# Another order of the first 32 weight chunks of an encoder block on eight cores: gated units between two value chunks and the keys

## The edit

The order of the first 32 chunks becomes: two value chunks, the sixteen of the gated units, four of the queries, the four of the keys, the other two value chunks, the other four of the queries. The side work moves with it: convolution beside the keys, attention from chunk 38 instead of 22. The eight gate chunks that were unsplit are split like the others. The sum of the squares of x goes from GpSimd to VectorE, the rotary gains from VectorE to GpSimd, and the mean square of the core's own tokens is taken early, by itself. The last quarters of x are loaded after the loads of chunks 34 and 35, and the extra slots of the ring are open at other chunks.

```diff
 def plan_order():
-    order = [("k", 0, 0), ("v", 0, 0), ("k", 0, 1), ("v", 0, 1), ("k", 0, 2), ("k", 0, 3), ("v", 0, 2), ("v", 0, 3)]
-    order += [("q", n, q) for n in range(2) for q in range(DQ)]
+    order = [("v", 0, 0), ("v", 0, 1)]
     order += [("glu", n, q) for n in range(DQ) for q in range(DQ)]
+    order += [("q", 0, q) for q in range(DQ)]
+    order += [("k", 0, q) for q in range(DQ)]
+    order += [("v", 0, 2), ("v", 0, 3)]
+    order += [("q", 1, q) for q in range(DQ)]
     order += [("gate", n, q) for n in range(N_GATE) for q in range(DQ)]
...
-PLAIN = (43, 45, 47, 49, 51, 53, 55, 57)
...
-XT_LOAD_AFTER = {1: 1, 7: 2, 11: 3}
-KV_AT = (None, 1, 5, 7)
-K_AT = 9
-CONV_AT = (43, 45, 47, 49, 51, 53, 55, 57)
-SCORES_AT = 22
+XT_LOAD_AFTER = {0: 1, 34: 2, 35: 3}
+KV_AT = {0: (4,), 1: (5, 6, 7), 26: (8, 9, 10, 11), 27: (12, 13, 14, 15)}
+K_AT = 29
+CONV_AT = {22: (0, 1), 23: (2,), 26: (3,), 27: (4,), 28: (5,), 40: (7,)}
+K_CHAIN_CONV = 6
+SCORES_AT = 38
...
-UNSPLIT = (*PLAIN, *(first(r) + q for r in range(ROUNDS) for first in (val_chunk, down_chunk) for q in range(DQ)))
+UNSPLIT = [first(r) + q for r in range(ROUNDS) for first in (val_chunk, down_chunk) for q in range(DQ)]
...
 def plan_slots():
     return ([(-1, N_CHUNKS)] * N_RING
-            + [(-1, 12), (-1, 15)]
-            + [(36, N_CHUNKS)]
-            + [(16, 32)]
-            + [(24, 78)]
+            + [(-1, 31)]
+            + [(20, N_CHUNKS)]
+            + [(2, K_END - 1)]
+            + [(2, V_END - 1)]
+            + [(36, 78)]
             + [(71, N_CHUNKS - 14)]
             + [(V_END - 1, N_CHUNKS)] * 2
-            + [(V_END - 1, 41)]
-            + [(36, N_CHUNKS)]
-            + [(42, N_CHUNKS)] * 2
+            + [(C_OF["v", 0, 2], 41)]
+            + [(52, N_CHUNKS)]
+            + [(58, N_CHUNKS)] * 2
             + [(OUT_C - 1, G_FIN_C - 1)])
...
             def load_xt(n):
                 if n >= 2:
-                    sp.wait_ge(chunk_used, C_OF["v", 0, n - 2] + 1)
+                    sp.wait_ge(chunk_used, C_OF["k", 0, n - 2] + 1)
                 sp.dma_start(kv_x[n % 2][:, :, :],
                              xt_all[:, KQ * n:KQ * n + KQ, :]).then_inc(xt_loaded[n], 16)
...
             def kv_low_of(k):
...
                 dve.scalar_tensor_tensor(out=kv_low[b][:, kk, :], in0=kv_x[b][:, kk, :], scalar=col("g_mix", k),
                                          in1=kv_high[b][:, kk, :].bitcast(F32), op0=ALU.mult,
                                          op1=ALU.subtract).then_inc(kv_low_ready, 1)
+                if k == 0:
+                    dve.tensor_copy(x_acc[:, :], x_sq[:, 0, :]).then_inc(x_accumulated, 1)
+                else:
+                    dve.wait_ge(x_accumulated, k)
+                    dve.tensor_tensor(x_acc[:, :], x_acc[:, :], x_sq[:, k % 3, :], ALU.add).then_inc(x_accumulated, 1)
```

More of the change, by code:

```diff
@@ L109 @@
 X_LOADS = 2
-PLAIN = (43, 45, 47, 49, 51, 53, 55, 57)
-PLAIN_END = PLAIN[-1] + 1
 COL = {}
@@ L122 @@
 N_COLS = _at
-XT_LOAD_AFTER = {1: 1, 7: 2, 11: 3}
-LOC_LOAD_AFTER = 3
-KV_AT = (None, 1, 5, 7)
-LOC_AT = 3
-MIX_COPY_AT = 8
-ROPE_GAIN_AT = 4
-K_AT = 9
[L132 to L140, removed]
-CONV_AT = (43, 45, 47, 49, 51, 53, 55, 57)
[L142 to L151, removed]
-SCORES_AT = 22
+XT_LOAD_AFTER = {0: 1, 34: 2, 35: 3}
+KV_AT = {0: (4,), 1: (5, 6, 7), 26: (8, 9, 10, 11), 27: (12, 13, 14, 15)}
+LOC_TOTAL_AT = 4
+LOC_MS_AT = 5
+K_RAW_AT = 28
+K_AT = 29
+V_STORE_AT = 31
+TURN_K_AT = 32
+KT_STORE_AT = 35
+GLU_DVE_AT = (7, 11, 15, 19)
+GLU_SIGMOID_AT = (11, 19)
+GLU_PRODUCT_AT = (12, 20)
+TURN_C_AT = (13, 20)
+C_STORE_AT = (15, 22)
+CONV_AT = {22: (0, 1), 23: (2,), 26: (3,), 27: (4,), 28: (5,), 40: (7,)}
+K_CHAIN_CONV = 6
+CONV_BIAS_AT = (28, 43)
+Q_DVE_AT = (22, 34)
+Q_ROPE_AT = 35
+TURN_Q_AT = 35
+QT_STORE_AT = 37
+BQK_LOAD_AT = 10
+GATE_LOAD_AT = (30, 47)
+SCORES_AT = 38
 MAX_AT = SCORES_AT + 4
@@ L207 @@
 QT_BANK = (6, 7)
-C_BANK = (2, 3)
-GLU_BANK = (2, 3, 0, 1)
+C_BANK = (2, 2)
+GLU_BANK = (0, 1, 0, 1)
+Q_BANK = (3, 1)
 G_FIN_C = gate_chunk(ROUNDS - 3)
@@ L225, in plan_slots @@
     return ([(-1, N_CHUNKS)] * N_RING
-            + [(-1, 12), (-1, 15)]
-            + [(36, N_CHUNKS)]
-            + [(16, 32)]
-            + [(24, 78)]
+            + [(-1, 31)]
[3 more added lines that the diff above has]
+            + [(36, 78)]
             + [(71, N_CHUNKS - 14)]
             + [(V_END - 1, N_CHUNKS)] * 2
-            + [(V_END - 1, 41)]
-            + [(36, N_CHUNKS)]
-            + [(42, N_CHUNKS)] * 2
+            + [(C_OF["v", 0, 2], 41)]
+            + [(52, N_CHUNKS)]
+            + [(58, N_CHUNKS)] * 2
             + [(OUT_C - 1, G_FIN_C - 1)])
 ATT_SLOT = N_RING
[L239 to L242, removed]
+GLU_SLOT = ATT_SLOT + 1
+LOC_X_SLOT = GLU_SLOT + 1
+LOC_XG_SLOT = LOC_X_SLOT + 1
+BIAS_SLOT = LOC_XG_SLOT + 1
 NEAR_SLOT = BIAS_SLOT + 1
@@ L273 @@
 NEAR_FREE = max(c for c in range(N_CHUNKS) if RING_SLOT[c] == NEAR_SLOT) + 1
-EARLY_FREE = max(c for c in range(MIX_C) if RING_SLOT[c] == EARLY_SLOT) + 1
-X_FREE = max(c for c in range(MIX_C) if RING_SLOT[c] == X_SLOT) + 1
 ATT_FREE = max(c for c in range(MIX_C) if RING_SLOT[c] == ATT_SLOT) + 1
@@ L324, in build @@
         r_gates = (r_kv, r_kv + 8 * KB)
-        slot_at = ([r_ring + s * CHUNK * 4 for s in range(N_RING)] + [r_att, r_x, r_x, r_k, r_bias, r_cn]
+        slot_at = ([r_ring + s * CHUNK * 4 for s in range(N_RING)] + [r_att, r_x, r_k, r_v, r_bias, r_cn]
                    + [r_kv_slot, r_kv_slot + 8 * KB, r_gates[1]] + [r_kt, r_v, r_att, r_k])
+        assert len(slot_at) == len(plan_slots())
         w_raw = [at(f"w_raw{s}", [CHUNK], F32, o) for s, o in enumerate(slot_at)]
@@ L352, in build @@
         loc_xg = at("loc_xg", [KD, LOC], F32, r_v)
-        mix_plain = at("mix_plain", [KD, MIX], F32, r_cn + KC * LOC * 4)
         loc_low = at("loc_low", [KD, LOC], F32R, r_loc + KD * LOC * 4)
@@ L367, in build @@
         v_tok = at("v_tok", [TT, ATTN_KV], F32, r_v)
-        conv_prod = at("conv_prod", [MIX // 2, CONV_K], F32, r_rope_k)
+        conv_prod = at("conv_prod", [MIX // 2, CONV_K], F32, r_cn + KC * LOC * 4)
         f_gate = at("f_gate", [WIDE], F32, r_loc)
@@ L472, in build @@
         loc_squared = sem("loc_squared")
-        mix_copied = sem("mix_copied")
         x_squared = sem("x_squared")
@@ L476, in build @@
         loc_folded = sem("loc_folded")
+        loc_totalled = sem("loc_totalled")
+        loc_ms_ready = sem("loc_ms_ready")
+        loc_rstd_ready = sem("loc_rstd_ready")
         x_totalled = sem("x_totalled")
@@ L588, in load @@
                     sp.wait_ge(c_turned, 2)
-                elif s == EARLY_SLOT:
-                    sp.wait_ge(kt_stored, KV_HEADS)
+                elif s == LOC_X_SLOT:
+                    sp.wait_ge(loc_scaled, KQ)
+                    sp.wait_ge(loc_squared, KQ)
+                elif s == LOC_XG_SLOT:
+                    sp.wait_ge(loc_high_ready, KQ)
+                    sp.wait_ge(loc_low_ready, KQ)
                 elif s == BIAS_SLOT:
@@ L593, in load @@
                 elif s == NEAR_SLOT:
-                    sp.wait_ge(chunk_used, PLAIN_END)
                     sp.wait_ge(c_low_ready, 2)
-                elif KV_SLOT <= s < KT_SLOT:
+                elif s == GATE_SLOT:
+                    sp.wait_ge(chunk_used, C_OF["v", 0, 2] + 1)
+                elif KV_SLOT <= s < GATE_SLOT:
                     sp.wait_ge(chunk_used, V_END)
@@ L625, in _ @@
                     load_xt(XT_LOAD_AFTER[c])
-                if c == LOC_LOAD_AFTER:
+                if c == 1:
                     for part in range(KQ):
@@ L682, in root @@
                 return pool.tensor_tensor(out, ms, neg_half[0:rows, :].to_broadcast([rows, n]), ALU.pow)
[L686 to L697, removed]
             pool.wait_ge(gain_loaded, 16)
@@ L710, in _ @@
                                    ALU.add).then_inc(loc_folded, 1)
-            accumulate(2)
-            accumulate(3)
+            pool.wait_ge(attn_par_loaded, 16 * 4)
+            k_gain = qkg[:, 1, :].rearrange("p (j two) -> p two j", two=2)
+            for n, (angle, which) in enumerate(((0, 0), (1, 1), (1, 0), (0, 1))):
+                pool.tensor_tensor(rope_k[:, n, :, :], rope_cs[:, angle, :, :],
+                                   k_gain[:, which, :].unsqueeze(1).to_broadcast([P, TT, HALF]),
+                                   ALU.mult).then_inc(k_rope_gained, 1)
+            gain = qkg[0:MIX, 0, :].rearrange("p (j two) -> p two j", two=2)
+            for n, (angle, which) in enumerate(((0, 0), (1, 1), (1, 0), (0, 1))):
+                pool.tensor_tensor(rope_q[0:MIX, n, :], rope_lc[0:MIX, angle, :], gain[:, which, :],
+                                   ALU.mult).then_inc(rope_gained, 1)
+            pool.wait_ge(loc_ms_ready, 1)
+            root(x_rstd[0:LOC, TT:TT + 1], x_ms[0:LOC, TT:TT + 1]).then_inc(loc_rstd_ready, 1)
             pool.wait_ge(meansq_ready, 1)
```

(108 more changed lines are left out.)

6 lines of the change are left out of this document (removed).

## The computation

```python
h = rmsnorm(x, norm_mix_g)                       # x: (1, 512, 2048), float32
z = h @ w_in + b_in                              # q 1024 | k 512 | v 512 | units 2048 | gates 4096
q, k, v, cv, gates = split(z)
q = rope(rmsnorm(q)); k = rope(rmsnorm(k))       # 8 query heads, 4 key heads of 128
a = attention(q, k, v) @ w_attn_o                # over all 512 positions
u, ug = split(cv)
c = depthwise_conv31(u * sigmoid(ug)) + conv_dw_b
c = silu(layernorm(c)) @ w_conv_o
g_a, g_c = split(sigmoid(gates))
x = x + (g_a * a + g_c * c) @ w_out
h2 = rmsnorm(x, norm_ffn_g)
gt, val = split(h2 @ w_ffn_up)                   # 2 x 5632
x = x + (silu(depthwise_conv3(gt)) * val) @ w_ffn_down
y = rmsnorm(x, norm_final_g)
```

## Where the time went without the edit

| | before |
|---|---|
| time, median of 2 runs | 787.23 us (786.03 to 788.43) |
| profiled execution | 785.19 us |
| its span, slowest core | 783.4 us (cores: 777.2 to 783.4) |
| granted TensorE clock, by core | 0.964 to 0.975 |
| PE busy | 690.6 us (88%) |
| VectorE busy | 461.5 us (59%) |
| ScalarE busy | 362.5 us (46%) |
| GpSimd busy | 46.9 us (6%) |
| DMA | 248.97 MB, mean 318 GB/s |

### One profiled run, no edit

The page is one execution under the profiler, slowest core; times in us unless marked ns, Lnnn a source line. Parts: engine busy times, 40 slices in busy tenths (PEclk is TensorE's granted clock), DMA queues, the critical chain, the costliest instruction groups (busy, mean ns, idle before and its releaser), DMA issues.

```text
span 783.4 us, 7637 instructions; the slowest of 8 cores (777.2 to 783.4 us)
## 1 busy us (share of the span) xinstructions
PE 690.6 (88%) x2970; PEld 376.7 (48%) x2970; DVE 461.5 (59%) x488; ACT 362.5 (46%) x434; POOL 46.9 (6%) x46
## 2 busy tenths in 40 slices
PE   5998999799999889999999999895969696967965
PEld 4886866465554346555664344342424233333421
DVE  5785296887699998899976425242423324143402
ACT  5653476578871439866764404322222314043203
POOL 3653200000000000000000000000000000000000
PEclk9998999899999999999999999998989898989999
DMA  9999269999799999999999999999999999999993
GB/s 260 299 329 326 95 198 305 344 344 348 263 315 335 340 346 338 337 329 340 343 339 343 342 339 338 342 338 339 342 338 342 341 338 345 339 338 338 342 333 124
DMA packets 36314, 248.97 MB, mean 318 GB/s; under 512 B 4301, under 2 KB 5135, under 8 KB 6671
## 3 DMA queue, kind: packets, MB, share of 16 engines
q1 hardware_dynamic: 35026, 244.60, 92.5%
q10 hardware_dynamic: 1252, 3.87, 1.8%
HBM read 247.93 MB, written 0.52 MB: 317 GB/s over the span
## 4 chain that ended last, share of the span: by engine, by line
PE 37%; DMA 23%; DVE 19%; issue 14%; ACT 4%; SPq 1%; POOL 1%; POOLq 0%; ACTq 0%; DVEq 0%
DMA w_raw<-w_down_dram 18%; DVE w_low L1130 10%; PE bank L1528 7%; PE bank L1509 6%; PE bank L1511 6%; PE bank L1510 6%; PE bank L1543 4%; PE bank L1545 3%; PE bank L1544 3%; DMA g_fin<-g_final_dram 3%; DVE conv_prod L1219 2%; DVE c_near L1221 2%; ACT w_high L765 2%; DMA kv_x<-xt_all_dram 1%; SPq L613 1%
## 5 line engine op out<-in xcount | busy, mean ns | idle before, releaser
L1130 DVE TENSOR_TENSOR w_low<-w_raw,w_high 128x2048 fp32r<-128x2048 f32 x130 | 295.0, 2286 | 144.8 <-ACT w_high L765 144.0
L765 ACT ACTIVATE w_high<-w_raw 128x2048 fp32r<-128x2048 f32 x130 | 246.6, 1911 | 143.6 <-DMA w_raw<-w_up_dram 91.8
L1509 PE MATMUL bank<-w_high,h_high 128*66 128x512 f32 x176 | 75.5, 429 | 34.7 <-DVE w_low L1130 34.7
L1528 PE MATMUL bank<-w_raw,f_u 128*64 128x512 f32 x344 | 82.2, 602 | 20.1 <-DMA w_raw<-w_down_dram 19.9
L1509 PE MATMUL bank<-w_high,loc_high 128*66 128x512 f32 (+1 forms) x192 | 79.2, 412 | 10.4 <-DVE w_low L1130 10.4
L1528 PE MATMUL bank<-w_raw,h_plain 128*64 128x512 f32 x352 | 80.4, 598 | 0.0
L1510 PE MATMUL bank<-w_low,loc_high 128*66 128x512 f32 (+1 forms) x192 | 76.4, 398 | 0.0
L1511 PE MATMUL bank<-w_high,loc_low 128*66 128x512 f32 (+1 forms) x192 | 76.4, 398 | 0.0
L1510 PE MATMUL bank<-w_low,h_high 128*66 128x512 f32 x176 | 74.9, 426 | 0.0
L1511 PE MATMUL bank<-w_high,h_low 128*66 128x512 f32 x176 | 74.1, 421 | 0.0
L1432 DVE TENSOR_SCALAR f_sum<-f_near,par 128x64 f32<-128x64 f32 x44 | 10.8, 310 | 97.5 <-ACT f_near L1051 97.5
(11 more groups left out here) (191 smaller groups left out, 777.1 us busy)
## 6 DMA issues: line engine op xcount, KB each, us to landing
w_raw<-w_up_dram SPq DMA_DIRECT2D x88, 1024.0 KB, 33.0
w_raw<-w_in_dram SPq DMA_DIRECT2D x63, 1024.0 KB, 15.1
w_raw<-w_down_dram SPq DMA_DIRECT2D x43, 1024.0 KB, 33.1
w_raw<-w_out_dram SPq DMA_DIRECT2D x16, 1024.0 KB, 10.5
w_raw<-w_attn_o_dram SPq DMA_DIRECT2D x8, 1024.0 KB, 16.1
w_raw<-w_conv_o_dram SPq DMA_DIRECT2D x8, 1024.0 KB, 9.3
kv_x<-xt_all_dram SPq DMA_DIRECT2D x3, 1024.0 KB, 14.1
gates<-b_in_dram ACTq DMA_DIRECT2D x2, 528.0 KB
```

The source lines that it names most:

```text
L765: act.activation(high, w_raw[s][:, :], ACT.Copy).then_inc(high_split, 1)
L1130: dve.tensor_tensor(low[:, :], raw[:, :], high, ALU.subtract).then_inc(low_split, 1)
L1509: pe.matmul(ps, high[:, k0 + kk, :], wh, start=start, stop=False)
L1528: ins = pe.matmul(ps[rows, :], own[:, k0 + kk, :], w_raw[RING_SLOT[c]][:, block_cols(kk)], start=first and kk < 2, stop=last and kk >= KQ - 2)
```

## Measured

The edit cost 2.4% of the run time.

The changed kernel takes 803.34 us (median of 11 runs), the kernel before beside it 786.10 us (10 runs). The ratio is 1.0243 (95% interval 1.0208 to 1.0277): 2.4% slower, against a forecast of 781 us. The ratio compares only the executions in which no core was slowed by a lower clock, so it isn't the quotient of the two medians.

What follows compares the result with a forecast made beforehand. The prediction took bytes and the time the load queue stands empty to bound the kernel. A gain of 6 us by 173 us, with about as much lost later as before, led to 781 us, between 765 and 795.

Steps and rivals of the forecast that it cites:

- What bounds the kernel: Whole kernel: bytes at 338 to 346 GB/s from 220 us on, and earlier empty queue time, set the end.
- Up to the first key chunk: Light chunks up to chunk 22: TensorE and the load queue keep even, reaching it near 90 us.
- The third part of x: Heavy chunks: queued behind some eleven loads, it lands near 128 us, wanted near 110; about 20 us of waiting.
- The end of the heavy chunks: Six key and value chunks end near 173 us, with 50 MB loaded against 47.9 before: 6 us gained.
- The loads were to lose about as much later as before: After the heavy chunks, from 173 us on: loads lose about what they lost before, so no further gain or loss.
- The way to the other side: Gate stage: splits, attention, last convolution hold the ring back 23 us over 36 chunks, 804 us; 0.12 for over 2% slower.

Runs made afterwards that it cites:

- both edits: Changed kernel with queries taken out of the bank before the convolution and third and fourth part of x on ScalarE's queue: 801.64 us, 1.0154 of the kernel before.

## Looking back

### Why the prediction was wrong

**The main cause.** The changed kernel is slower because its queue of weights stands empty for longer before 300 us; after that both kernels are bound by the same bytes at the same rate. It had moved 83.4 MB by 300 us where the kernel before had moved 89.2; at 339 GB/s the difference of about 5.8 MB is 17 us, and the span grew by 16.5. Up to 220 us that is 10.4 us, from 220 to 300 us 6.4.

The largest part that the runs could assign comes from two waits of TensorE in the keys: for a bank that VectorE emptied only behind two convolution tiles (7.5 us), and for the third part of x (4.9 us), with some 2 us behind each of them at half the clock. A run with both waits taken away (the queries out of the bank first, no load of the third and fourth part of x) stood at 1.0098 of the kernel before, where the changed kernel stood at 1.0227 (1.0203 to 1.0251): 10.1 of 18.2 us, with 2.1 MB fewer to load. With all bytes loaded, the queries out of the bank first and the wait for x only shortened (its last parts on ScalarE's queue), it was 5.8 us by the ratios and 7.2 by the medians. The next cost is the ring: three extra slots open 16 chunks later, and in the kernel before that alone made the time 1.0045 (1.0026 to 1.0065) of itself, 3.5 us. If the two add up, which no run tried, that is some 9 to 14 of 18 us; the rest no run has isolated.

**What bounds the kernel: right.** The forecast was that bytes and empty time of the queue set the end. The share is 1.00 from 300 us on in the changed kernel, the bytes are the same, and the spans differ by what the queue lost before. (It read the rate too evenly: from 235 us on the slices of the kernel before have 329 to 346 GB/s, not 338 to 346.)

**Up to the first key chunk, wrong by 14 us.** The forecast let TensorE and the queue of loads keep even to the first key chunk, number 22, near 90 us. The first matmul of the keys was at 103.7 us. From 40 to 104 us the DMA share is 1.00, so the loads pace the light chunks. But by 100 us they had moved 31.4 MB, where 342 GB/s would be 34.2, mostly for a slow start (243 GB/s in the first 20 us), and 2.3 MB of it were biases and tables on the other queue (6.6 us at 342 GB/s). The last weights of a chunk then still have to pass ScalarE (1.9 us) and VectorE (2.3 us) before TensorE has them. The queue was full all the while, so the delay cost nothing there. It cost later, as the heavy chunks, and with them the slots of the ring, were done later. No run moved this start.

**The bank of the queries: missed.** The forecast had no wait at the start of the keys. Four token tiles need four banks, and the fourth held the first half of the queries. The instruction that empties it stands behind 9.9 us of convolution in VectorE's order, so TensorE waited 7.5 us. The program has both lines: the wait for the queries in the key chunk, and the convolution of chunk 22 ahead of the line that empties the bank. That the convolutions cost nothing where TensorE is slow holds only while nothing that TensorE waits for stands behind them.

**The third part of x: the mechanism was right, the size was off.** Behind a full queue it was to land near 128 us and cost 20 us. It landed at 138, behind loads that still filled the queue, and TensorE waited 4.9 us, because the keys had begun late and had waited for the bank, which hid most of it. With the bank emptied first, in a run at a lower clock, the wait for x grew to 8.5 us.

**The end of the heavy chunks: the term that turned the sign.** The six chunks of keys and values were to run from 90 to 173 us, with a gain of 6 us by then. They ran from 103.7 to 187 us, and by 180 us 2.5 MB, or 7.4 us, were lost. Their length of 83 us was right by luck: the forecast had 20 us of waiting for x, the run had 12.4 us in two waits and some 4 us at the 1.2 GHz level behind them. So against the forecast the end is late because the start was.

**The loads were to lose about as much later as before: wrong.** From 180 to 300 us the changed kernel moved 35.9 MB against 39.1, 9.6 us more lost. A part of it is the end of the same hole; in the gates proper, from 220 to 300 us, it is 6.4 us. The forecast had no term for the slots of the ring. Those that attention leaves behind open at 52 and 58 and not at 36 and 42, since attention runs 16 chunks later, so from about chunk 60 on a load waits for the chunk 14 or 15 before it and not 17. In the kernel before this alone cost 3.5 us. Together the two terms make the whole miss: 6 us gained became 7.4 lost, and nothing more later became 9.6, 23 us in all, and 803.3 us is 22 above the forecast of 781.

**The way to the other side.** It was given as all splits, attention and convolution slowing the gate stage by 23 us, for 804 us. The time fits, the reason doesn't: from 220 to 300 us 6.4 us were lost and not 23. With eight gate chunks unsplit again nothing was gained (1.0252 of the kernel before, 1.0202 to 1.0303), but at a low clock; a small part for the splits at full clock is not excluded.

**The range.** 765 to 795 us rested on two terms, the gain up to 173 us and nothing after it, and both missed to the same side. No error was counted for the start of the keys, on which the whole chain of later times hung.

### What to carry to other kernels

Where loads run in a ring ahead of the engines, count the loss as bytes not moved by the time at which the queue is full for good, stretch by stretch; a busy engine says nothing of it. When work is moved beside a slow stage to fill an idle engine, look in that engine's order for the small instructions that free a bank or a buffer, and put them first. And when a phase moves later, the buffers that it sets free come later too: list how many chunks back each load waits, before and after.

### What the runs showed of the hardware

**An instruction of VectorE with two inputs ran in less than half the time once GpSimd had no additions beside it.** The low part of x, the same instruction on the same shape, before and after (duration ns min/median/max):

```profile
L1151 DVE SCALAR_TENSOR_TENSOR kv_low<-kv_x,par,kv_high x16: 1195/1778/1820, 6.1 to 73.2; 128x512 fp32r<-128x512 f32 x16
```

```profile
L1140 DVE SCALAR_TENSOR_TENSOR kv_low<-kv_x,par,kv_high x16: 739/748/1310, 7.0 to 155.3; 128x512 fp32r<-128x512 f32 x16
```

Before, GpSimd added up the squares of x at the same time, 1548 ns an addition; after, VectorE does it itself in 685 ns (medians). So the sums cost VectorE nothing: 748 + 685 = 1433 ns is less than 1778. The splits of 128x2048, which have none of these additions beside them, took 2286 ns before and 2288 after. The Trainium skill, SBUF — State Buffer, section "Who interferes with whom", says that a VectorE instruction with two SBUF inputs contends with a GpSimd instruction that reads SBUF; the two rows agree. No run here moved this addition alone.

**A queue of its own isn't a fast lane.** With both edits, 1 MB of x issued from ScalarE while SyncE's queue was full took 11.5 and 11.4 us to land, hardly less than the 13.5 us behind the weights on SyncE's queue. The Trainium skill, DMA: Bandwidth & Descriptors, section "Queues, rings and completion order", says that each DMA engine goes round between the queues that have work, a packet at a time. From that an even share would be an estimate of 6 us for 1 MB at half of 342 GB/s. The measured landing is about twice that, and the measurement decides. How the two queues shared the engines no trace here shows, and not all of the time need be sharing: the fourth part of x in the changed kernel, issued at 135.4 us when the queue was about to run dry (20 GB/s from 141 us on), still took 7.6 us.

**Loads left out of a starved stretch gained next to nothing.** The two loads of x that one run left out take 6.1 us at 342 GB/s. With them (on ScalarE's queue, the bank emptied first) the heavy chunks ended at 180.2 us and the kernel took 801.64 us, a ratio of 1.0154. Without them (the bank not emptied first) the heavy chunks ended between 179.2 and 182.8 us on the cores at full clock, and it took 801.03 us, 1.0126: 0.6 to 2.2 us less. No run left out loads alone, with everything else the same.
